# Two-layer hybrid trunk: x scaled before it is transposed, and the order of each layer's first part rearranged

### Which function is being tuned?

```python
def rms_norm(x, g):
    return x * lax.rsqrt(jnp.mean(x * x, axis=-1, keepdims=True) + NORM_EPS) * g

def hybrid_layer(x, ...):
    h = rms_norm(x, norm_g)
    proj = jnp.einsum('bsd,de->bse', h, w_in)            # 1024 x 10008
    u_lru, u_s5, qkv_ret, q_nsa, kv_nsa, bg_nsa, gate_paths, merge = split_columns(proj, IN_SIZES)
    y_lru = rg_lru_mixer(u_lru, ..., lru_lambda)          # uses softplus(-lru_lambda)
    y_s5 = s5_mixer(u_s5, ...)                            # diagonal state space model, 32 groups of 16
    y_ret = retention_mixer(...)
    y_nsa = nsa_mixer(...)                                # compress_blocks, selection, window
    ys = jnp.stack([y_lru, y_s5, y_ret, y_nsa], axis=2) * jax.nn.silu(gate_paths)
    branch = jnp.einsum('bsnw,nwd->bsnd', ys, w_branch)
    merged = jnp.sum(jax.nn.sigmoid(merge) * branch, axis=2)
    return x + jnp.einsum('bsd,de->bse', merged, w_out)

# s5_mixer: x_re, x_im = u B^T per group; associative scan with a = exp(lambda dt); y = Re(C h) + d u
# compress_blocks: gelu(blocks (2048 long) @ w1) @ w2, for keys ("ck") and values ("cv")
```

### What was edited?

x is multiplied by the inverse root on VectorE into `merged`, and TensorE transposes that, where it multiplied x by a scaled identity. In the first layer the means are taken per token tile, the weight casts and their low parts come ahead of the S5 parameters, and all raw units are requested ahead of the constants. h_lo is taken from PSUM in one operation for each k, and h_full is written after it. In both layers long products (parts of ret_v, nsa_kv, gate_s5, gate_lru) are put between the bursts of short S5 and compression products; VectorE's list follows (make_v(1) after two units of nsa_kv, softplus of the LRU's lambda after gate_lru's low parts), and the load of the compression weights "ck" is requested three units later. The diff, cut to its core (the softplus block is moved unchanged):

```diff
-            nc.scalar.activation(merged[:, t, e], x[:, t, e], ACT.Square,
+            nc.scalar.activation(flat(h_full[:, 4 * half + 2 * t:4 * half + 2 * t + 2, :]), x[:, t, e], ACT.Square,
                                  accum_out=st[:, 4 + 2 * half + t:5 + 2 * half + t]).then_inc(sq, 1)
 
         def mean_of_first_half(dve, l, link):
 
-            Layer(dve, l).wait_ge(sq, TT if l else 2 * TT)
+            Layer(dve, l).wait_ge(sq, TT)
             link(nc.vector.tensor_scalar(st[:, 0:2], st[:, 4:6], 1.0 / D, EPS, ALU.mult, ALU.add))
+
+        def input_mean(dve, t, link):
+
+            dve.wait_ge(sq, 2 * t + 2)
+            link(nc.vector.tensor_scalar(st[:, t:t + 1], st[:, 4 + t:5 + t], 1.0 / D, EPS, ALU.mult, ALU.add))
+            nc.vector.scalar_tensor_tensor(st[:, t:t + 1], st[:, 6 + t:7 + t], 1.0 / D, st[:, t:t + 1],
+                                           ALU.mult, ALU.add).then_inc(var, 1)
...
-        def scaled_identity(dve, l, t):
+        def scaled_x(dve, l, t):
 
             Layer(dve, l).wait_ge(rstd, t + 1)
-            nc.vector.tensor_scalar(diag[:, t, :], ident, st[:, 2 + t:3 + t], None, ALU.mult).then_inc(diag_done, 1)
+            for half in range(2):
+                e = slice(512 * half, 512 * half + 512)
+                nc.vector.tensor_scalar(merged[:, t, e], x[:, t, e], st[:, 2 + t:3 + t], None, ALU.mult).then_inc(x_scaled, 1)
 
         def turn_x(pe, l, t):
 
-            Layer(pe, l).wait_ge(diag_done, t + 1)
             for k in range(KD):
+                if k % 4 == 0:
+                    Layer(pe, l).wait_ge(x_scaled, 2 * t + k // 4 + 1)
                 at = (k % 2) * T + t * P
-                last = nc.tensor.matmul(M[:, k // 2, at:at + P], x[:, t, k * P:(k + 1) * P], diag[:, t, :], start=True, stop=True)
+                last = nc.tensor.transpose(M[:, k // 2, at:at + P], merged[:, t, k * P:(k + 1) * P], ident)
...
+                        prefetch(0)
                         sp.wait_ge(cleared, 1)
                         load_vectors(queue, 0, VECTORS_A)
-                        prefetch(0)
-                        prefetch(1)
+                        for u in range(1, N_RAW):
+                            prefetch(u)
                         queue.dma_start(const[:, P:N_CONST], a["constants"][:, P:N_CONST]).then_inc(const_loaded, 16)
-                        prefetch(2)
-                        prefetch(3)
...
-                    cw1_at = {UNIT_END[CHUNK["ret_v"]] + 1: "ck", UNIT_END[CHUNK["gate_s5"]] + 2: "cv"}
+                    cw1_at = {UNIT_END[CHUNK["nsa_kv"]] + 2: "ck", UNIT_END[CHUNK["gate_s5"]] + 2: "cv"}
...
-                    if l == 0:
-                        parameters(0)
-                        cast_input(0, 0)
-                        cast_input(0, 1)
                     for k in range(KD):
+                        if l == 0 and k in (0, 4, 6):
+                            cast_input(0, max(0, k // 2 - 1))
                         if k % 2 == 0:
                             act.wait_ge(xT_done, k // 2 + 1)
                         run(h_hi[:, k, :], M[:, k // 2, (k % 2) * T:(k % 2 + 1) * T], ACT.Copy, hhi_done,
                             scale=vec[:, V_NORM + k:V_NORM + k + 1])
                     if l == 0:
-                        cast_input(0, 2)
                         cast_input(0, 3)
+                        parameters(0)
                     for k in range(KD):
+                        if k % 2 == 0:
+                            act.wait_ge(hlo_done, k + 2)
...
-                    cast_units(UNIT_END[CHUNK["gate_s5"]] + 2)
-                    hidden_turned(0, "ck")
...
+                    hidden_turned(0, "ck")
                     keep_y(1)
-                    next_cast("cv")
+                    cast_units(UNIT_END[CHUNK["gate_lru"]] + 1)
                     hidden_rows(1, "cv")
+                    cast_units(UNIT_END[CHUNK["gate_lru"]] + 2)
...
+                    def parameters_e(s):
+
+                        stage = Layer(vector, s)
                         stage.wait_ge(dt_exp, 1)
                         link(v.tensor_tensor(S(19), lam_i, S(8), ALU.mult))
                         v.tensor_tensor(S(9), S(11), S(8), ALU.mult).then_inc(mag_arg, 1)
...
-                        mean_of_first_half(vector, 0, link)
-                        for t in range(TT):
-                            mean_square(vector, 0, t)
+                        input_mean(vector, 0, link)
+                        scaled_x(vector, 0, 0)
+                        input_mean(vector, 1, link)
                         expand_dt(vector, 0)
+                        scaled_x(vector, 0, 1)
                         vector.wait_ge(ident_loaded, 16)
                         keep_vectors(vector, 0)
-                        for t in range(TT):
-                            scaled_identity(vector, 0, t)
                         parameters_a(0)
+                        input_lo(0, 0)
+                        input_lo(0, 1)
+                    input_lo(l, 2)
+                    input_lo(l, 3)
+                    if l == 0:
+                        parameters_e(0)
+                    for k in range(KD):
+                        if k % 2 == 0:
+                            dve.wait_ge(hhi_done, k + 2)
+                        v.scalar_tensor_tensor(h_lo[:, k, :], M[:, k // 2, (k % 2) * T:(k % 2 + 1) * T],
+                                               vec[:, V_NORM + k:V_NORM + k + 1], h_hi[:, k, :].bitcast(f32),
+                                               ALU.mult, ALU.subtract).then_inc(hlo_done, 1)
+                    if l == 0:
                         parameters_b(0)
                         vector.wait_ge(const_loaded, 16)
-                        input_lo(0, 0)
-                        input_lo(0, 1)
-                        parameters_c(0)
-                    input_lo(l, 2)
-                    input_lo(l, 3)
-                    if l:
-                        parameters_c(l)
-                    for k in range(0, KD, 2):
-                        dve.wait_ge(hhi_done, k + 2)
-                        dve.wait_ge(hfull_done, k + 2)
-                        v.tensor_tensor(flat(h_lo[:, k:k + 2, :]), flat(h_full[:, k:k + 2, :]),
-                                        flat(h_hi[:, k:k + 2, :]).bitcast(f32), ALU.subtract).then_inc(hlo_done, 2)
+                    parameters_c(l)
                     parameters_d(l)
...
-                    make_v(1)
...
+                    split_lo("nsa_kv", 0, 1)
+                    make_v(1)
+                    split_lo("nsa_kv", 2, 3)
                     scan_steps(0)
-                    split_lo("nsa_kv", 0, 1)
                     scan_out(0)
-                    split_lo("nsa_kv", 2, 3)
+                    split_lo("gate_s5", 0, 1)
                     angles(1)
-                    split_lo("gate_s5", 0, 1)
+                    split_lo("gate_s5", 2)
                     scan_in(1)
-                    split_lo("gate_s5", 2)
+                    split_lo("gate_s5", 3)
                     scan_steps(1)
-                    split_lo("gate_s5", 3)
                     scan_out(1)
                     keep_kernels(1)
                     conv()
                     split_lo("gate_lru", 0, 1, 2, 3)
+                    e, s_, s2, q_, m_ = S(1)[:, 0:4], S(6)[:, 0:4], S(6)[:, 4:8], S(7)[:, 0:4], S(7)[:, 4:8]
+                    dve.wait_ge(lam_exp, 1)
...
+                        parameters_e(l + 1)
...
-                        scaled_identity(vector, l + 1, 0)
+                        scaled_x(vector, l + 1, 0)
                         mean_square(vector, l + 1, 1)
-                        scaled_identity(vector, l + 1, 1)
+                        scaled_x(vector, l + 1, 1)
...
-                            mm(proj[1][:, 0:P], diag[:, 0, :], diag[:, 0, :], start=True, stop=True)
+                            mm(proj[1][:, 0:P], blank[:, :], blank[:, :], start=True, stop=True)
                         tensor.wait_ge(ident_loaded, 16)
+                        turn_x(tensor, 0, 0)
                         turn_vectors(tensor, 0)
-                        for t in range(TT):
-                            turn_x(tensor, 0, t)
+                        turn_x(tensor, 0, 1)
...
+                    chunk("ret_v", range(0, 1))
                     chunk_kernels(0)
-                    pe.wait_ge(hlo_done, KD)
-                    chunk("ret_v", 0)
+                    chunk("ret_v", range(1, 3))
                     turn_w(1, 0)
-                    chunk("ret_v", 1)
+                    chunk("ret_v", range(3, 4))
                     turn_w(1, 1)
-                    chunk("nsa_kv")
+                    chunk("nsa_kv", 0)
                     state_inputs(1)
+                    chunk("nsa_kv", 1)
                     own_outputs(0)
                     state_outputs(0)
+                    chunk("gate_s5", 0)
                     compress(0, "ck")
-                    chunk("gate_s5", 0)
```

(57 more changed lines are left out.)

### What does the profiler show before the change?

How to read it: one execution, slowest core, us unless ns; L and a number is a source line. 1 busy time by engine, 2 the same in 40 slices (tenths; PEclk the granted TensorE clock), 3 DMA queues, 4 the chain that set the end, 5 groups by cost and what they waited for, 6 DMA issues and landing times.

```text
span 760.4 us, 14637 instructions
## 1 busy us (share of the span) xinstructions
PE 740.1 (97%) x6046; PEld 630.6 (83%) x6046; DVE 486.6 (64%) x773; ACT 418.8 (55%) x673; POOL 304.3 (40%) x135
## 2 busy tenths in 40 slices
PE   7999899999999999999999998999999999999996
PEld 7888789889888888878898887888898788888785
DVE  4989977583679453534778898576564966153344
ACT  6686624546653656455458664354465546655441
POOL 3000000005778976788200000000555989766740
PEclk9999999999999999999999999999999999999999
DMA  8559464564355545555545775466635456545541
GB/s 257 149 168 283 157 224 145 176 235 139 92 157 166 169 140 166 169 164 167 147 97 167 254 189 191 144 217 194 193 98 152 136 149 186 164 135 175 170 135 55
DMA packets 87009, 126.85 MB, mean 167 GB/s; under 512 B 22072, under 2 KB 32672, under 8 KB 86944
## 3 DMA queue, kind: packets, MB, share of 16 engines
q1 hardware_dynamic: 86768, 125.89, 55.0%
q10 hardware_dynamic: 176, 0.04, 0.0%
HBM read 124.86 MB, written 1.05 MB: 166 GB/s over the span
## 4 chain that ended last, share of the span: by engine, by line
PE 85%; issue 7%; POOL 4%; DVE 1%; ACT 1%; ACTq 0%; POOLq 0%; DVEq 0%
PE proj L1695 62%; POOL w_lo L685 4%; PE M L1690 4%; PE proj L1732 4%; PE proj L1736 2%; PE M L2078 2%; PE proj L1763 2%; PE M L1883 1%; PE M L1894 1%; PE M L1851 1%; PE proj L1769 1%; PE proj L1785 1%; PE M L2052 1%; PE M L1955 1%; PE M L2047 1%
## 5 line engine op out<-in xcount | busy, mean ns | idle before, releaser
L685 POOL TENSOR_TENSOR w_lo<-raw,w_hi 128x1024 fp32r<-128x1024 f32 x112 | 287.9, 2601 | 408.4 <-ACT w_hi L707 385.3
L707 ACT ACTIVATE w_hi<-raw 128x1024 fp32r<-128x1024 f32 x200 | 206.5, 1054 | 111.9 <-PE proj L1695 64.7
L1695 PE MATMUL proj<-w_hi,h_hi 128*128 128x512 f32 x544 | 216.4, 398 | 1.5 <-POOL w_lo L685 1.5
L1695 PE MATMUL proj<-w_hi,h_lo 128*128 128x512 f32 x544 | 212.2, 390 | 0.0
L1695 PE MATMUL proj<-w_lo,h_hi 128*128 128x512 f32 x544 | 211.9, 389 | 0.0
L1695 PEld LDWEIGHTS proj<-w_hi,h_hi 128*128 128x128 f32 x544 | 102.2, 188 | 24.3 <-issue 2.7
L1695 PEld LDWEIGHTS proj<-w_hi,h_lo 128*128 128x128 f32 x544 | 102.1, 188 | 21.7
L1695 PEld LDWEIGHTS proj<-w_lo,h_hi 128*128 128x128 f32 x544 | 102.2, 188 | 20.4 <-issue 0.5
L1282 DVE TENSOR_TENSOR w_lo<-raw,w_hi 128x1024 fp32r<-128x1024 f32 x80 | 95.0, 1221 | 33.2 <-ACT w_hi L707 32.8
L1695 PE MATMUL proj<-w_hi,ys_hi 128*128 128x512 f32 x128 | 50.9, 397 | 0.5 <-POOL w_lo L685 0.5
L1695 PE MATMUL proj<-w_hi,ys_lo 128*128 128x512 f32 x128 | 50.0, 390 | 0.0
(11 more groups left out here) (335 smaller groups left out, 1200.5 us busy)
## 6 DMA issues: line engine op xcount, KB each, us to landing
raw<-in_w_in SPq DMA_DIRECT2D x152, 512.0 KB, 4.2
raw<-in_w_branch SPq DMA_DIRECT2D x32, 512.0 KB, 3.9
raw<-in_w_out SPq DMA_DIRECT2D x16, 512.0 KB, 4.6
raw<-in_s_w_glu SPq DMA_DIRECT2D x8, 512.0 KB, 4.8
raw<-in_w_in SPq DMA_DIRECT2D x8, 256.0 KB, 3.1
merged<-in_nsa_ck_w SPq DMA_DIRECT2D x4, 512.0 KB, 7.1
mt<-in_nsa_ck_w SPq DMA_DIRECT2D x4, 512.0 KB, 9.0
merged<-in_nsa_cv_w SPq DMA_DIRECT2D x4, 512.0 KB, 4.5
```

What stands on the lines that cost most here:

```text
L685: nc.gpsimd.tensor_tensor(w_lo[:, slot(s, l), 0:n * w], raw[:, u % N_RAW, 0:n * w], w_hi[:, slot(s, l), 0:n * w].bitcast(f32), ALU.subtrac ...
L707: i = nc.scalar.activation(out_, in_, func, **kw)
L1695: last = mm(dst, left[i], right[j], start=start and n == 0, stop=stop and n == 2, skip_group_check=True)
```

### What were the times without the change?

| what | before |
| --- | --- |
| time, median of 3 | 762.28 us |
| profiled execution, its own time | 762.22 us |
| span in the profile | 760.4 us |
| TensorE (PE) busy | 740.1 us, 97% |
| VectorE (DVE) busy | 486.6 us, 64% |
| ScalarE (ACT) busy | 418.8 us, 55% |
| GpSimd (POOL) busy | 304.3 us, 40% |
| granted TensorE clock, mean | 0.997 |

### What was predicted before the run?

TensorE was taken to bound the kernel, busy 740.1 of 760.4 us; 762.3 - 2.5 (start) - 1.2 (turn of x) - 2.4 (bursts) = 756.2 us, between 751.5 and 760.5.

### Faster or slower?

Run time went up by 2.3%.

The changed kernel takes 780.25 us (median of 6 runs, 777.99 to 783.50) where the kernel before took 762.72 (761.28 to 763.43) beside it: 1.0234 times as long, 95% interval 1.0211 to 1.0258. The forecast was 756.2 us. TensorE's work hardly changed (743.1 us busy, 740.1 before); the span grew from 760.4 to 778.6 us.

A forecast was written before the change was run, and what follows sets the result against it.

The forecast's parts named there:

- The start: First layer's start: weight casts ahead of S5 parameters let eight transposes begin about 3.5 us sooner; 2.5 us counted as kept.
- The turn of x between the layers: Between layers: sixteen transposes replace 3.81 us of TensorE work, saving 2.06 us, less 0.8 us of waiting; 1.2 us counted.
- The stops on issue: State outputs and compression: TensorE idles 4.9 us on issue; long products between bursts win back half, 2.4 us.
- the third: Third place counted, the bursts of short products: long products between them give instruction supply time, 2.4 us gained.
- VectorE's fullness: Both layers: VectorE, nearly full until 100 us, makes TensorE wait 3 us each, ending at 764.5 us; slower: 0.06.

### Why was the prediction wrong?

**The start.** Forecast: with weights cast ahead of the S5 parameters the eight transposes after the first product come about 3.5 us sooner, and 2.5 us are kept. They began at 25.35 us instead of 28.42, 3.07 sooner: right in kind. In the traces of the seven other kernels with this start it was 1.1 to 2.8 us. In the one with 1.1 (ck's compression alone put back) the first product began at a granted clock of 0.50; in the changed kernel it began at 1.00.

**The turn of x between the layers.** Forecast: 1.2 us. From the last addition to x to the next product it took 4.00 us instead of 4.84: 0.84 us. Right in kind; the new scaling and the wait for the second tile's root ate 0.4 us more than estimated.

**The two together.** With the start and the turn alone the kernel took 757.98 us against 761.95: a gain of 4.0 us, where 3.7 were forecast. By that run's trace the agreement is luck. Its first layer ended 0.9 us later than before, though its start was 2.0 us sooner. TensorE had waited 1.6 us for low parts; the cast in front of one of them came at 66.72 us (66.85 before), as its load was asked for behind the 2 MB of the compression weights. And after a stop of 2.24 us on issue TensorE ran at a granted clock of 0.50 (88 to 90 us). So nothing of the start was kept in that layer. The gain lies in the second layer: 0.84 us at the turn, and the stops on issue of 2.29 and 0.87 us of the kernel before, which were not there.

**The stops on issue.** Forecast: half of 4.9 us. 2.5 us were left on the state outputs and none on the compression: 2.4 us gained, as said. But the runs do not show that the long products between the bursts did it. With the products in their old order the stops shrank as far: to 2.2 us with the start and the turn alone, to 2.8 us with TensorE's list alone put back. The number came out, its reason stays unshown, and each figure is of one profiled execution. Why TensorE stops there with no engine to wait for was not tested.

**The step that failed** is the third, which let long products stand between the bursts for nothing, with the risk put at VectorE's fullness and at 3 us a layer, ending at 764.5 us. The bursts are not filler. They feed the S5 work of ScalarE and VectorE, and the products that were moved need things that this work releases. The main cause of the outcome is TensorE's new order: with that order alone taken back (and ScalarE's two copies and casts that belong to it) the kernel took 759.08 us, with it kept 780.25, so without it 21 us of the time go. About half of them need VectorE's new list as well: with VectorE's list put back and TensorE's new order kept the kernel took 769.35 us, 11.4 more than the start and the turn alone (the later request of ck is in both figures), while VectorE's new list and that request without TensorE's new order cost 1.1. Taken back one after the other, TensorE's order falls into two halves of about the same size, and both lead to the same place:

- *Longer products ahead of the bursts* (10.1 us, measured by giving back the other half: 769.14 against 759.08). With a unit of ret_v ahead of the kernels' burst, three units instead of two stood ahead of the S5 transposes, and ScalarE's copy of these started 3.1 us later. ScalarE and VectorE work through fixed lists, so casts, a low part, make_v(1), the scan, angles(1) and trig(1) all came 3.1 us later, and behind them in ScalarE's list stand the copies that free nsa_kv's PSUM half.
- *Gate products ahead of the compressions* (11.1 us more, with ScalarE's turned hidden rows and casts that go with them). nsa_kv, gate_s5 and gate_lru use the same half of PSUM; the compressions use the other. In the kernel before, a compression stood between two of them and gave the evacuation its time. Moved behind, TensorE came to gate_s5 with nothing else to do: it stopped for 6.5 us in the first layer and 7.5 in the second. The first half of gate_s5 began at 90.59 us, where it had begun at 90.56 before: the early place won nothing, the start's gain went into the stop, and the compression was still to be done. The later compression of ck also held up cv's load, and behind that load the weights of gate_lru, which cost another 4.1 us in two stops.

By the changed kernel's trace the sum closes. The two waits are 13.9 + 4.1 = 18.0 us. After each of the four stops TensorE ran slow: the next 48 product instructions took 7.54, 7.50, 8.35 and 7.50 us, where 48 of them had taken 5.95 before: 7.1 us together. That is 25.1 lost; 3.1, 0.8 and 2.4 gained, and a single stop of 0.9 us on issue before that is gone. 25.1 - 7.2 = 17.9 us, and the span grew by 18.2.

The slow products show in the granted clock. In the changed kernel, by stretches of TensorE (us, PE busy (x), granted clock, DMA share, GB/s):

```profile
84.20:87.00 2.80, 0.00 (x0) 1.00 0.23 86
87.00:90.50 3.50, 0.00 (x0) 0.54 0.00 0
90.60:93.00 2.40, 2.40 (x11) 0.50 0.00 0
95.00:98.00 3.00, 3.00 (x27) 1.00 0.01 3
```

The clock fell to 0.50, the 1.2 GHz level, while TensorE stood still, and came back to 1.00 (2.4 GHz) only after it had worked again. The Trainium skill, "TensorE: Matmul & The Clock Gate", section "What's actually happening", says that an idle array is held at 1.2 GHz and that activity releases it; in this stretch the trace agrees with both. At the shorter stop ahead of gate_lru the clock was still 1.00 during the stop and fell to 0.50 only when TensorE was at work again:

```profile
111.40:113.80 2.40, 0.02 (x3) 1.00 0.90 315
116.00:118.00 2.00, 2.00 (x12) 0.50 0.81 251
```

**What else the runs say.** No other single list explains it: moving only nsa_kv's copies ahead of the trigonometry gave 768.49 us, only ck's compression ahead of gate_s5 770.25, both 768.17, and VectorE's old order 769.35. Each gives back 10 to 12 us and they do not add up, since each takes away one link and the next one holds TensorE a little less. After both moves it was a low part of gate_lru on VectorE (5.0 us) and the kernels' copy (3.1 us). The forecast named VectorE, 80 to 90% busy, as the risk. Measured from 19 to 95 us it was busy 92% before (69.9 of 76 us) and 86% (65.5) in the slower kernel: the busy share did not show the loss, which came through work that waits for other work. The Trainium skill, "Trainium Architecture — The Big Picture", section "Inside one NeuronCore", says that each engine has its own instruction stream and that they meet only through semaphores; these runs show what that means for a delay: 3.1 us, late at ScalarE's copy of the transposes (63.32 us instead of 60.20), were still 3.1 us at VectorE's angles(1) (82.13 instead of 79.01) and 3.2 at the end of nsa_kv's copies (91.6 instead of 88.4).

Left open: which of the moved pieces of the first half counts most (the kernels' burst, the transposes, or nsa_kv's halves); they were taken back together. The half with the long products was not taken back alone, so the 10.1 and 11.1 us hold for the order in which they were measured. Nor was the later request of ck taken back alone. With VectorE's list back, ScalarE stood ahead of trig(1) with a cast whose load was queued behind ck's 2 MB (84.88 us, though the angles began at 74.43).

### What carries over to other kernels?

An engine at 97% with hardly a wait is in balance with the lists of the others, not independent of them. Before long work is put ahead of a short burst, follow the burst's result through every list it passes to the next PSUM half, buffer or load that TensorE asks for; the burst belongs as early as its inputs allow, and long products behind it. Keep products that share a PSUM half apart by one that uses the other, and look at a new stop twice: for its own length, and for slow products after it (1.55 to 2.4 us behind each of the four stops here, but next to nothing behind the stops of 1.34 and 1.75 us with TensorE's list put back, where the 48 instructions took 6.01 us).

### What was not expected of the hardware?

- A stop of 1.7 us ahead of gate_lru in the second layer was followed by products as slow (7.50 us for 48 instructions, 5.95 before) as one of 2.4 us in the first. Just ahead of the 1.7 us TensorE had stood on issue for another 1.7. A stop of 6.5 us cost 1.6 us of slow products, one of 7.5 us 2.4. The length of the stop does not settle it: with nsa_kv's copies moved ahead, 3.34 us ahead of gate_lru in the first layer were followed by 5.99 us for 48 instructions, 2.02 us in the second layer by 7.46.
- The stops on issue around the state outputs and the compressions differ from kernel to kernel: 4.9 us before, 2.5 in the changed kernel, 2.2 with the start and the turn alone (products in their old order), 2.8 with TensorE's list alone back, and 0.2 us with long products among the first bursts and the compressions back ahead of the gates. Each is one profiled execution. What supplies TensorE at these places was not measured.
